# Moving the decay-and-add of the carried memory from VectorE to GpSimd in an mLSTM head

## The diff under test

CPO + AB * CM was four VectorE operations a head, two in slot 2 and two in slot 3. Now GpSimd scales CM in place by AB, once TensorE has read it for the last time (carry_mm), fills the fourth masked value tile, and then adds CM to CPO. The semaphore counts are adapted: cp_fin grows by three a head, psum_old by four. SyncE waits for GpSimd's add ahead of the store of C_p, and for VectorE's carried sums instead of carry_mm ahead of the load of the next head's tile.

```diff
@@ SyncE, phase B
                 if b == 2:
-                    sp.wait_ge(psum_old, OLD0 + 8 * h + 8)
+                    sp.wait_ge(cp_fin, FIN0 + 3 * h + 3)
                     sp.dma_start(o["C_p"][0, 0, bass.ds(h, 1)].rearrange("h (k p) v -> p (h k) v", p=P), CPO[:]).then_inc(cps_out, 16)
-                    sp.wait_ge(carry_mm, CARRY0 + h + 1)
+                    sp.wait_ge(psum_old, OLD0 + 4 * h + 4)
@@ GpSimd, phase B
             vm(2)
+            cm = CM[(h + 1) % 2]
+            pool.wait_ge(carry_mm, CARRY0 + h + 1)
+            pool.tensor_scalar(cm[:], cm[:], AB[:, h, 2:3], 1.0, ALU.mult, ALU.mult).then_inc(cp_fin, 1)
             vm(3)
+            pool.wait_ge(cp_ev, 4 * h + 4)
+            pool.wait_ge(cp_fin, FIN0 + 3 * h + 2)
+            pool.tensor_tensor(CPO[:], CPO[:], cm[:], ALU.add).then_inc(cp_fin, 1)
             vm(4)
@@ TensorE, phase B
-            pe.wait_ge(cp_fin, FIN0 + h + 1)
+            pe.wait_ge(cp_fin, FIN0 + 3 * h + 1)
@@ VectorE, phase B
-                        dve.wait_ge(psum_old, OLD0 + 8 * h + 4)
+                        dve.wait_ge(psum_old, OLD0 + 4 * h + 4)
@@ VectorE, carried_sums
-                    dve.wait_ge(psum_old, OLD0 + 8 * h + k)
+                    dve.wait_ge(psum_old, OLD0 + 4 * h + k)
@@ VectorE, slots
-                if r is None:
-                    for dt in (2 * (q - 2), 2 * (q - 2) + 1):
-                        dve.wait_ge(cp_ev, 4 * h + 4)
-                        dve.scalar_tensor_tensor(CPO[:, dt], CM[(h + 1) % 2][:, dt], AB[:, h, 2:3], CPO[:, dt], ALU.mult, ALU.add).then_inc(psum_old, 1)
```

## The program it belongs to

```
def step(carry, inp):
    C, n, m = carry
    ...
    num = a[..., None] * jnp.einsum('bhtd,bhdv->bhtv', qc, C) + jnp.einsum('bhts,bhsv->bhtv', s, vc)
    ...
    decay = jnp.exp(b[..., -1] + m - m_new)
    wk = kc * jnp.exp(g - m_new[..., None])[..., None]
    C_new = decay[..., None, None] * C + jnp.einsum('bhsd,bhsv->bhdv', wk, vc)
```

## Where the time went without the edit

| | |
|---|---|
| median of 3 runs | 3134.55 us (3133.36 to 3134.84) |
| profiled execution, its time | 3134.55 us |
| its span | 3132.8 us |
| mean granted TensorE clock | 0.981 |
| TensorE busy | 2985.7 us, 95% of the span |
| VectorE busy | 1684.0 us, 54% |
| ScalarE busy | 857.6 us, 27% |
| GpSimd busy | 1076.9 us, 34% |
| GpSimd busy in 1620 to 1750 us (about the first head) | 12.65 us |
| chain that ended last | PE 82%, DVE 8%, ACT 4%, issue 3%, POOL 1% |

### One profiled run, no edit

One profiled execution on the slowest core, in us unless ns is written; L12 is line 12 of the kernel. 1 busy time (PEld: TensorE's weight loads), 2 busy tenths in 40 slices (PEclk: granted clock), 3 DMA queues, 4 the chain that ended last, 5 costly groups with the idle time before them and its releaser, 6 DMA issues.

```text
span 3132.8 us, 50098 instructions
## 1 busy us (share of the span) xinstructions
PE 2985.7 (95%) x19348; PEld 2766.6 (88%) x19348; DVE 1684.0 (54%) x2547; ACT 857.6 (27%) x1503; POOL 1076.9 (34%) x753
## 2 busy tenths in 40 slices
PE   7998899999999999999988989897999999999998
PEld 7885789999999989999966867676998999999997
DVE  5877455444444555433458686868325354444445
ACT  4000542222222224111143444444104222222211
POOL 3232123555555533333201011102232355455553
PEclk9999999999999999999999999999999999999999
DMA  8555211111111113333246473729410111111121
GB/s 229 142 131 140 88 41 54 42 34 46 53 48 54 54 45 128 112 107 122 77 160 230 151 261 120 282 102 319 156 54 29 55 45 42 40 47 47 54 74 56
DMA packets 278257, 318.97 MB, mean 102 GB/s; under 512 B 25909, under 2 KB 217653, under 8 KB 276898
## 3 DMA queue, kind: packets, MB, share of 16 engines
q1 hardware_dynamic: 257777, 250.82, 26.1%
q10 hardware_dynamic: 13048, 40.28, 3.3%
q0 software_dynamic: 7296, 25.96, 2.3%
HBM read 225.68 MB, written 92.19 MB: 101 GB/s over the span
## 4 chain that ended last, share of the span: by engine, by line
PE 82%; DVE 8%; ACT 4%; issue 3%; DMA 1%; PEld 1%; POOL 1%; SPq 0%; ACTq 0%; DVEq 0%; another core or an unknown queue 0%; POOLq 0%; PEldq 0%
PE ps L447 19%; PE ps L448 19%; PE ps L449 19%; PE ps L882 3%; PE ps L881 3%; PE ps L883 3%; PE ps L2539 2%; PE ps L1494 1%; PE ps L1579 1%; PE ps L1553 1%; PE ps L1516 1%; PE ps L1471 1%; PE ps L1517 1%; PE ps L1518 1%; PE ps L1133 1%
## 5 line engine op out<-in xcount | busy, mean ns | idle before, releaser
L447 PE MATMUL ps<-AH,WH 128*128 128x352 f32 x3072 | 999.4, 325 | 5.4 <-POOL WL L434 2.1
L448 PE MATMUL ps<-AL,WH 128*128 128x352 f32 x3072 | 985.6, 321 | 0.0
L449 PE MATMUL ps<-AH,WL 128*128 128x352 f32 x3072 | 985.6, 321 | 0.0
L447 PEld LDWEIGHTS ps<-AH,WH 128*128 128x128 f32 x3072 | 576.9, 188 | 31.0 <-issue 23.6
L448 PEld LDWEIGHTS ps<-AL,WH 128*128 128x128 f32 x3072 | 578.0, 188 | 1.1 <-issue 0.2
L449 PEld LDWEIGHTS ps<-AH,WL 128*128 128x128 f32 x3072 | 577.1, 188 | 0.0
L432 POOL TENSOR_SCALAR WH<-RAW 128x1024 fp32r<-128x1024 f32 x152 | 179.8, 1183 | 953.2 <-PEq L454 754.6
L434 POOL TENSOR_TENSOR WL<-RAW,WH 128x1024 fp32r<-128x1024 f32 x152 | 401.7, 2643 | 12.7
L1105 DVE TENSOR_TENSOR X<-X,ps 128x352 f32<-128x352 f32 x432 | 225.0, 521 | 264.6 <-PE ps L883 134.1
L996 ACT ACTIVATE SGF<-ps 128x352 f32<-128x352 f32 x192 | 88.8, 462 | 680.1 <-PE ps L449 680.0
L447 PE MATMUL ps<-HH,WH 128*128 128x352 f32 x768 | 249.6, 325 | 0.0
(11 more groups left out here) (375 smaller groups left out, 4979.5 us busy)
## 6 DMA issues: line engine op xcount, KB each, us to landing
RAW<-in_ffn_w SPq DMA_DIRECT2D x128, 512.0 KB, 3.7
CT<-in_state_mlstm_C SPq DMA_DIRECT2D x32, 1024.0 KB, 6.7
out_C_s<-CT SPq DMA_DIRECT2D x32, 1024.0 KB, 6.1
RAW<-in_ml_w_in SPq DMA_DIRECT2D x32, 512.0 KB, 3.9
RAW<-in_conv_w_pw SPq DMA_DIRECT2D x24, 512.0 KB, 8.4
STK<-u_scratch SPq DMA_DIRECT2D x64, 184.0 KB, 3.9
xc_scratch<-XC ACTq DMA_DIRECT2D x16, 528.0 KB, 2.7
so_scratch<-SO ACTq DMA_DIRECT2D x16, 528.0 KB, 3.7
```

The costliest lines, as they stand in the source:

```text
L447: pe.matmul(ps[:, bank, 0:CW], wh[:, k, cols], hi[:, k, cs], start=(k == 0), stop=False)
L448: pe.matmul(ps[:, bank, 0:CW], wh[:, k, cols], lo[:, k, cs], start=False, stop=False)
L449: mm = pe.matmul(ps[:, bank, 0:CW], wl[:, k, cols], hi[:, k, cs], start=False, stop=(k == nk - 1))
```

## A guess before measuring

TensorE was taken to set the time where the change acts. A gain of 0.4 us in all, about cancelled by SBUF overlap, gave no measurable change: 3134.2 us, range 3130.5 to 3138.0.

## Measured

Run time went up by 0.67%.

| | before | after |
|---|---|---|
| median of 4 runs | 3134.7 us (3133.36 to 3137.99) | 3156.65 us (3152.49 to 3159.12) |
| ratio | 1 | 1.0067, 95% interval 1.0049 to 1.0085 |
| span of the profiled execution | 3132.8 us | 3158.8 us |
| mean granted TensorE clock | 0.981 | 0.977 |
| VectorE busy | 1684.0 us | 1698.2 us |

The change makes the kernel slower by 22 us, 0.67%. VectorE lost four operations in each head, 1.41 us a pair and 11.3 us in all, and is busy for 14.2 us more. Something stretched what it kept, by some 25 us.

The account below looks back on a forecast made before the run.

Parts of the forecast that it names:

- The four operations taken from VectorE in each head are hidden behind TensorE, so next to nothing is gained: Stretch from 1656 to 1672 us, first head: 2.8 us a head leaves VectorE, mostly becoming idle; gain 0.1 us a head.
- The fourth masked value tile and the store of the prompt memory have room for GpSimd's new work: Tile ends near 1670.8, wanted at 1678.03, 7 us of room; GpSimd's sum ends near 1676.2, before the store at 1677.69.
- Nothing added lies on the path: In each head, GpSimd's added scaling (2.4 us) and sum (5.3 us) over 128x2048 delay nothing on the path.
- GpSimd and VectorE overlapping in SBUF may cost some tenths of a us, which cancels the gain: Where both engines work in SBUF, overlap costs some tenths of a us, about cancelling the 0.4 us gain in all.
- If VectorE is slowed by a fifth while GpSimd works, 6 us are lost and the time is 3140.5 us: Strongest way to slower: over GpSimd's 7.7 us a head, 1.5 us lost, reaching the scores' chain; slower had chance 0.09.

## Review

### Why the prediction was wrong

The main cause: GpSimd's add of 128x2048, with both inputs in SBUF, holds a VectorE sum that also reads both its inputs from SBUF until the add ends. This halving sum of 128x256 takes 5.27 us instead of 0.42, in every head. TensorE waits 4.79 us for it and then works for 4 us at a granted clock of 0.50. With the add left out and the scaling kept, the kernel took 3132.38 us against 3132.52 for the kernel before in the same comparison (ratio 0.9996); with both it took 3156.65 against 3134.7 (1.0067).

- "The four operations taken from VectorE in each head are hidden behind TensorE, so next to nothing is gained": right. With them gone and nothing put on GpSimd in their place the kernel took 3138.16 us, 1.0015 of the kernel before, and the stretch where they stood was 9.17 us long in both. The 0.1 us a head that was counted as gain is too small to be seen in any run.
- "The fourth masked value tile and the store of the prompt memory have room for GpSimd's new work": right. The tile was ready at 1669.74, and the store still goes out just behind the sample store ahead of it (1682.95 after 1682.54). GpSimd's own durations were guessed a little high, 2.4 and 5.3 us for a scaling of 1.97 and an add of 4.49.
- "Nothing added lies on the path": this step failed. It looked only for those who wait by a semaphore for GpSimd's result. The add delays an operation that shares no data and no semaphore with it, and TensorE waits for that operation.
- "GpSimd and VectorE overlapping in SBUF may cost some tenths of a us, which cancels the gain": this is the term that was mis-sized. In each head the first halving sum was held for 1.0 us under the scaling, and the second for 4.85 us, under the end of the fill of the value tile and the whole of the add; without the add the second was held for only 0.38. In a kernel where the sums stand behind two memory updates and a weighting of the scores, these kept 0.74 and 0.42 us in the midst of the add, for one of their inputs lies in PSUM, and the sum that takes 0.68 us when free stood until the add ended (3.34 us).
- "If VectorE is slowed by a fifth while GpSimd works, 6 us are lost and the time is 3140.5 us": this way to a slower kernel had the direction right, and the wrong shape and size. It is no slowdown by a share: what is left of the GpSimd instruction is paid by one operation.
- What the hold became downstream was not priced either. In the first head TensorE lost 4.79 us standing and 1.9 us at the lower clock (4.01 us from the variance product to the next scores, against 2.09), 7.0 us in all from sample 2's product to sample 3's, of which 0.6 came back. The four heads make 26.4 us, and the profiled spans differ by 26.0.

The Trainium skill states the rule, "SBUF — State Buffer", section "Who interferes with whom": a VectorE instruction with two SBUF inputs contends with a GpSimd instruction that reads SBUF, and the loser is blocked, not throttled, while one with at most one SBUF input, outside certain modes, does not contend. The traces here agree: 5.27 us for two SBUF inputs, 0.74 and 0.42 us with one of them in PSUM.

The hold could have been read in the trace of the kernel before, at another place, in the MLP of the first layer. There GpSimd's add and VectorE's subtraction of 128x352 (0.52 us when free) overlap:

```profile
999.21 0.52 DVE L1023 TENSOR_TENSOR HL<-HR,HH 128x352 fp32r<-128x352 f32 x1
...
1001.75 2.52 DVE L1023 TENSOR_TENSOR HL<-HR,HH 128x352 fp32r<-128x352 f32 x1
...
1001.34 2.54 POOL L742 TENSOR_TENSOR WL<-RAW,WH 128x1024 fp32r<-128x1024 f32 x1
```

The same form takes 0.52 us alone and 2.52 us when it meets the GpSimd instruction, and it ends 0.39 us after it.

### What to carry to other kernels

Before moving work from VectorE to GpSimd, list what VectorE does while the new GpSimd instruction runs, and look for sums, products and copies whose inputs all lie in SBUF: the first of them can be held for the rest of that instruction, and it matters if TensorE waits for it. Cutting the GpSimd add into four helped only with a semaphore wait between the parts (1.0019 of the kernel before, against 1.0087 back to back). Starting the long add behind the operation that counts moved the hold to a less costly one (1.0022, against 1.0067 for the change as it was made). Moving operations off a VectorE that waits for TensorE gained nothing here to begin with.

### What the runs showed that was not expected

- The add cut into four instructions back to back let VectorE in nowhere (one sum of 128x256 held for 5.70 us), though VectorE's sum had begun 0.50 us before the first part's recorded start (1667.38 and 1667.88). It then stood behind the fill of the value tile, and the add was served first when this ended. Between the scaling and that fill VectorE's first sum did get in. Why the two handovers differ was not tested.
- With a semaphore wait between the parts, which left 0.07 to 0.08 us between them, VectorE's operations took 2.04 and 1.37 us, and each ended 0.3 us after a part of the add. A copy later took 1.07 us and ended behind the last part.
- A VectorE copy with one SBUF input (128x256, 0.28 us when free) was held as well, 3.33 us, and a GpSimd instruction with one large input (the scaling, 1.97 us) held VectorE's sum by 1.0 us. In the other direction, the fourth value tile took 1.12 us on GpSimd instead of 0.69 behind the held sum.
- Not every VectorE operation that reads only SBUF is held. At the end of the kernel before, a reciprocal of 128x1 takes its 0.15 us in the midst of a GpSimd sum of 2.34 us:

```profile
3118.09 2.34 POOL L665 TENSOR_TENSOR YR<-YR,GB 128x1024 f32<-128x1024 f32 x1 [2.35 <-ACT YR L660]
...
3119.51 0.15 DVE L643 RECIPROCAL RSD<-SDT 128x1 f32<-128x1 f32 x1
```

- A reciprocal of 128x256, in the kernel whose add waits for the sums, took 1.74 us, as when free (1.75), though GpSimd filled a value tile for the first 0.6 us of it (fill recorded from 1678.35 to 1679.23, reciprocal from 1678.59). What parts these from the copy was not tested.
- After TensorE stood for 4.79 us its granted clock was 0.50 for the next 4 us. With the add in four parts with pauses, where it stood for 2.52 us, the clock was 0.59 over 1671 to 1675, the next 4 us.
